# First norm of a chunk in 128x512 blocks, and the GLU's gate by one hyperbolic tangent

## The diff under test

The tiles of a prompt chunk are squared and added up as before, but the sums of four tiles go side by side into `acc1`, are summed over the partitions by one product, and get one root; multiplication, scale and shift then go by blocks of 128 channels by 512 frames, in the slots of the tables `MULT`, `SHIFT_ODD` and `SHIFT_EVEN`. For this the whole `x` of a chunk is resident, in two buffers in turn in place of a ring of three tiles, and the squares are written into the half of `hT` that isn't in use; the loads of `x` move accordingly. The gate is written as 1 + tanh(g/2), with half the `u_a` weights, so the sigmoid takes one ScalarE operation in place of three and the product on VectorE becomes a scalar_tensor_tensor. The diff, cut to its core:

```diff
--- before.py
+++ after.py
...
-    rstd = [z((128,), F32) for _ in range(2)]
+    acc1 = z((512,), F32)
+    rstd = [acc1[:, 0:128], acc1[:, 128:256]]
...
-    xring = [z((8, 128), F32) for _ in range(3)]
-    sqx = z((8, 128), F32)
+    xodd = z((4, 8, 128), F32)
...
+    xeven = qT32[:, :, 512:1024]
...
+    def xblock(j, k):
+
+        return xeven[:, k].rearrange("p (i t) -> p i t", i=4) if j == 2 else xodd[:, :, k, :]
+
+    def sqbuf(t):
+
+        half = hT[t // 4 % 2].rearrange("p a b -> p (a b)").bitcast(F32)[:, 1024 * (t % 2):1024 * (t % 2) + 1024]
...
-    def steps_of(j):
-
-        return ((3, 4, 6, 7), (3, 5, 6, 7), (4, 6, 7, 7)) if j == 0 else ((0, 2, 4, 5), (1, 3, 4, 5), (2, 4, 5, 6))
+    def squares_at(j):
+
+        return (4, 4, 5, 5) if j == 0 else (0, 1, 2, 3)
+
+    def sum_at(j):
+
+        return 6 if j == 0 else 4
+
+    MULT = [{(6, "end"): (0, 1), (7, "sum"): (2,), (7, "gain"): (3, 4), (7, "end"): (5, 6, 7)}] + 3 * [
+        {(4, "end"): (0, 1), (5, "sum"): (2,), (5, "gain"): (3,), (6, "sum"): (4,), (6, "gain"): (5,), (6, "end"): (6,),
+         (7, "sum"): (7,)}]
+    SHIFT_ODD = [{(7, "sum"): (1,), (7, "gain"): (3,), (7, "end"): (5, 7)}] + 3 * [
+        {(5, "gain"): (1,), (5, "end"): (3,), (6, "end"): (5,), (7, "gain"): (7,)}]
+    SHIFT_EVEN = [{(7, "k"): (0,), (7, "q"): (2,), (7, "end"): (4, 6)}] + 3 * [
+        {(5, "k"): (0,), (5, "q"): (2,), (6, "q"): (4,), (7, "k"): (6,)}]
...
@@ sync_program
-        load_x(4)
...
-        load_x(5)
+        for t in range(4, 8):
+            load_x(t)
...
-        load_x(6)
...
         for j in range(4):
-            order = ((None, 7), (0, None), (1, 8), (2, None), (None, 9), (3, 10)) if j == 0 else (
-                (None, 4 * j + 7), (None, 4 * j + 8), (0, 4 * j + 9), (1, 4 * j + 10), (2, None), (3, None))
-            for c, t in order:
-                if c is not None:
-                    store_kv(4 * j + c)
-                if t is not None and t <= 16:
+            if j in (1, 3):
+                e.wait_ge(*at("h_lo", j, 6))
+                e.wait_ge(*at("h_hi", j, 7))
+                for t in tiles_of[3] if j == 1 else (16,):
                     load_x(t)
+            for c in range(4):
+                store_kv(4 * j + c)
+                if j == 0 and c == 1:
+                    e.wait_ge(*at("xsq", 7))
+                    for t in tiles_of[2]:
+                        load_x(t)
...
@@ gpsimd_program, tree
+            out = v[:, 0] if t < 4 else acc1[:, 128 * (t % 4):128 * (t % 4) + R]
+            e.tensor_tensor(out=out, in0=v[:, 0], in1=v[:, 1], op=ALU.add).then_inc(*sig("pool.tree", t))
...
@@ scalar_program
+        def root1(j):
+            n = chunks[j][1]
+            e.wait_ge(*at("ns1", j))
+            e.activation(out=acc1[:, 0:n], in_=bank(7)[:, 0:n], func=AF.Ln, scale=1.0 / D, bias=eps_t).then_inc(
+                *sig("rstd_act.ln1", j))
+            e.wait_ge(*at("rstd_act.ln1", j))
+            e.activation(out=acc1[:, 0:n], in_=acc1[:, 0:n], func=AF.Exp, scale=-0.5).then_inc(*sig("rstd_act.r1", j))
+
+        def shift_even(j, s, slot):
+            for k in SHIFT_EVEN[j].get((s, slot), ()) if j < 3 else ():
+                e.wait_ge(*at("xn", j + 1, k))
+                e.activation(out=hT[(j + 1) % 2][:, k].rearrange("p (i t) -> p i t", i=4), in_=xblock(j + 1, k),
+                             func=AF.Identity, scale=A1[:, k, 0:1], bias=B1[:, k, 0:1]).then_inc(*sig("h_lo", j + 1, k))
...
         def glu(j, c):
...
-            e.activation(out=sgt[:, 0:n], in_=bank(b)[:, 0:n], func=AF.Exp, scale=-1.0).then_inc(*sig("glu_act.exp", j, c))
-            e.wait_ge(*at("glu_act.exp", j, c))
-            e.activation(out=sgt[:, 0:n], in_=sgt[:, 0:n], func=AF.Ln, bias=one_t).then_inc(*sig("glu_act.ln", j, c))
-            e.wait_ge(*at("glu_act.ln", j, c))
-            e.activation(out=sgt[:, 0:n], in_=sgt[:, 0:n], func=AF.Exp, scale=-1.0).then_inc(*sig("glu_act.sig", j, c))
+            e.activation(out=sgt[:, 0:n], in_=bank(b)[:, 0:n], func=AF.Tanh, scale=0.5).then_inc(*sig("glu_act", j, c))
...
-                        root(t, rstd[t % 2], sum_bank(t), "")
-                        modulate_lo(t, xbuf(t), hT[(j + 1) % 2][:, :, 128 * c:128 * c + 128], A1, B1, "")
...
                     head_square(i, 1)
+                    shift_even(j, s, "k")
                     head_root(i, 1)
                     head_square(i, 0)
+                    if s == sum_at(j) and nxt:
+                        root1(j + 1)
+                    shift_even(j, s, "q")
                     head_root(i, 0)
...
                     if s > 4:
                         heads_q(i - 1)
+                    shift_even(j, s, "end")
...
@@ vector_program
+        def multiply(j, s, slot):
+            for k in MULT[j].get((s, slot), ()) if j < 3 else ():
+                if k == 0:
+                    e.wait_ge(*at("rstd_act.r1", j + 1))
+                x = xblock(j + 1, k)
+                e.tensor_tensor(out=x, in0=x, in1=acc1.rearrange("p (i t) -> p i t", i=4), op=ALU.mult).then_inc(
+                    *sig("xn", j + 1, k))
+
+        def shift_odd(j, s, slot):
+            for k in SHIFT_ODD[j].get((s, slot), ()) if j < 3 else ():
+                e.wait_ge(*at("xn", j + 1, k))
+                e.tensor_scalar(out=hT[(j + 1) % 2][:, k].rearrange("p (i t) -> p i t", i=4), in0=xblock(j + 1, k),
+                                scalar1=A1[:, k, 0:1], scalar2=B1[:, k, 0:1], op0=ALU.mult, op1=ALU.add).then_inc(
+                    *sig("h_hi", j + 1, k))
...
-            e.tensor_copy(out=w_u[:, c], in_=wa32[c]).then_inc(*sig("w_u_cast", c))
+            e.tensor_scalar(out=w_u[:, c, :, 0:128], in0=wa32[c][:, :, 0:128], scalar1=0.5, scalar2=None,
+                            op0=ALU.mult).then_inc(*sig("w_u_cast", c))
+            e.tensor_copy(out=w_u[:, c, :, 128:256], in_=wa32[c][:, :, 128:256]).then_inc(*sig("w_u_cast", c))
...
-                for c, t in enumerate(nxt):
-                    if steps_of(j)[2][c] == s:
-                        times_root(t, xbuf(t), xbuf(t), rstd[t % 2], "")
-                        modulate_hi(t, xbuf(t), hT[(j + 1) % 2][:, :, 128 * c:128 * c + rows(t)], A1, B1, "")
...
-                        e.tensor_tensor(out=uT[:, s, 30 + t0:542 + t0], in0=pa, in1=sgt, op=ALU.mult).then_inc(
+                        e.scalar_tensor_tensor(out=uT[:, s, 30 + t0:542 + t0], in0=sgt, scalar=1.0, in1=pa,
+                                               op0=ALU.add, op1=ALU.mult).then_inc(
                             *sig("u", j, s))
...
@@ tensor_program
+        def norm_sum1(j):
+            n = chunks[j][1]
+            e.wait_ge(*at("aug_dve.cum", j - 1))
+            e.wait_ge(*at("pool.tree", tiles_of[j][-1]))
+            mm(bank(7)[:, 0:n], ones, acc1[:, 0:n], True, True).then_inc(*sig("ns1", j))
...
```

More of the change, by code:

```diff
@@ L178, in emit @@
     Ks = [z((NH, 70), BF16) for _ in range(2)]
+    w_f = z((64,), BF16)
     z = Zone(62976, 119296)
@@ L243, in xbuf @@
             return xpre[:, t]
-        return xring[(t - 4) % 3] if t < 16 else xring[0].rearrange("p a b -> p (a b)")[:, 0:512].rearrange(
-            "p (a b) -> p a b", a=8)
+        if t == 16:
+            return xS
+        return xeven[:, :, 128 * (t % 4):128 * (t % 4) + 128] if t // 4 == 2 else xodd[:, t % 4]
+    def xblock(j, k):
+        return xeven[:, k].rearrange("p (i t) -> p i t", i=4) if j == 2 else xodd[:, :, k, :]
+    def sqbuf(t):
+        half = hT[t // 4 % 2].rearrange("p a b -> p (a b)").bitcast(F32)[:, 1024 * (t % 2):1024 * (t % 2) + 1024]
+        return half.rearrange("p (a b) -> p a b", a=8) if t < 16 else half[:, 0:512].rearrange("p (a b) -> p a b", a=8)
     def bc_tok(m):
@@ L311, in sum_bank @@
     def sum_bank(t):
-        return 6 + t % 2 if t < 4 else 7 if t < 8 else (4, 5, 7, 7)[t % 4]
+        return 6 + t % 2 if t < 4 else 7
     def bank_of(*event):
@@ L476, in gpsimd_program, with tree @@
         e.dma_start(out=small_c, in_=I["small_c"]).then_inc(*sig("consts_b", by=16))
-        def tree(t, sq, sq_event, end):
+        def tree(t):
             R = rows(t)
[L480 to L486, removed]
+            v = sqbuf(t)
+            e.wait_ge(*at("xsq", t))
+            e.tensor_tensor(out=v[:, 0:4], in0=v[:, 0:4], in1=v[:, 4:8], op=ALU.add).then_inc(*sig("pool.t4", t))
+            e.wait_ge(*at("pool.t4", t))
+            e.tensor_tensor(out=v[:, 0:2], in0=v[:, 0:2], in1=v[:, 2:4], op=ALU.add).then_inc(*sig("pool.t2", t))
+            e.wait_ge(*at("pool.t2", t))
+            if t == 4:
+                e.wait_ge(*at("xr", 3))
+            elif t > 4 and t % 4 == 0:
+                e.wait_ge(*at(*(("xn", t // 4 - 1, 7))))
+            out = v[:, 0] if t < 4 else acc1[:, 128 * (t % 4):128 * (t % 4) + R]
+            e.tensor_tensor(out=out, in0=v[:, 0], in1=v[:, 1], op=ALU.add).then_inc(*sig("pool.tree", t))
         for t in range(4):
-            tree(t, sqx, "xsq", "")
+            tree(t)
         e.wait_ge(*at("consts_2"))
```

(95 more changed lines are left out.)

27 lines of the change are left out of this document (13 added, 14 removed).

## The computation

```python
h = _rmsnorm(x, norm1_g) * (1 + scale) + shift
z = h @ w_in
u_a, u_g, q, k, v, f = jnp.split(z, [...], axis=-1)      # 512, 512, 512, 512, 512, 8 columns
u = u_a * jax.nn.sigmoid(u_g)
q = _rmsnorm(q.reshape(b, t, N_HEADS, HEAD_DIM), q_norm_g)
k = _rmsnorm(k.reshape(b, t, N_HEADS, HEAD_DIM), k_norm_g)
v = v.reshape(b, t, N_HEADS, HEAD_DIM)
logf = jax.nn.log_sigmoid((f + b_f).astype(jnp.float32))
```

## The kernel as it stood

| what | value |
|---|---|
| time, median of 3 runs | 1125.09 us (1120.99 to 1127.11) |
| profiled execution, its own time | 1127.35 us |
| its span, slowest core (core 2) | 1125.8 us |
| spans of the 8 cores | 1114.8 to 1125.8 us |
| mean granted TensorE clock, by core | 0.944 to 0.957 |
| TensorE busy | 955.0 us (85% of the span) |
| ScalarE, VectorE, GpSimd busy | 433.3, 397.0, 227.7 us |

### Its profile

How to read it: one execution, slowest core, us unless ns; L and a number is a source line. 1 busy time by engine, 2 the same in 40 slices (tenths; PEclk the granted TensorE clock), 3 DMA queues, 4 the chain that set the end, 5 groups by cost and what they waited for, 6 DMA issues and landing times.

```text
span 1125.8 us, 20274 instructions; the slowest of 8 cores (1114.8 to 1125.8 us)
## 1 busy us (share of the span) xinstructions
PE 955.0 (85%) x7138; PEld 465.8 (41%) x7138; DVE 397.0 (35%) x747; ACT 433.3 (38%) x713; POOL 227.7 (20%) x302
## 2 busy tenths in 40 slices
PE   0358788888578779797698888999999999999998
PEld 0224334345344334344343344444444444444453
DVE  2665565654222652535235443222211222111111
ACT  2245666565345666677835552111111111000000
POOL 2225344534513232221042330000000000000000
PEclk9979889999689989898888999999999999999999
DMA  9885423122957457572984122454422220531311
GB/s 280 299 261 143 113 80 109 47 76 78 88 119 144 100 118 134 127 117 32 198 260 150 75 85 38 94 94 85 84 39 38 38 39 1 187 129 59 132 57 56
DMA packets 59475, 123.93 MB, mean 110 GB/s; under 512 B 21104, under 2 KB 33904, under 8 KB 55280
## 3 DMA queue, kind: packets, MB, share of 16 engines
q1 hardware_dynamic: 51600, 82.15, 24.2%
q0 software_dynamic: 7200, 36.29, 18.5%
q10 hardware_dynamic: 576, 4.19, 1.2%
HBM read 122.98 MB, written 26.33 MB: 133 GB/s over the span
## 4 chain that ended last, share of the span: by engine, by line
PE 54%; ACT 13%; SPq 9%; DVE 8%; issue 8%; DMA 4%; POOL 3%; ACTq 1%; DVEq 0%; POOLq 0%
PE ps L1317 54%; SPq L414 9%; DVE arena L1062 2%; POOL arena L633 2%; ACT arena L727 1%; DVE arena L925 1%; ACT arena L847 1%; ACT arena L673 1%; DMA arena<-xt 1%; DMA arena<-w_qk 1%; ACT arena L787 1%; ACT arena L691 1%; DMA arena<-w_ada 1%; ACT arena L736 1%; DVE arena L1229 1%
## 5 line engine op out<-in xcount | busy, mean ns | idle before, releaser
L1317 PE MATMUL ps<-arena 128*128 128x512 bf16 (+6 forms) x6802 | 935.1, 308 | 147.8 <-DVE arena L943 28.7
L1317 PEld LDWEIGHTS ps<-arena 128*128 128x128 bf16 (+1 forms) x6802 | 445.7, 101 | 629.4 <-issue 281.0
L787 ACT ACTIVATE arena<-ps 128x1024 bf16<-128x1024 f32 (+1 forms) x160 | 139.4, 893 | 86.0 <-PE ps L1317 84.4
L1243 DVE TENSOR_TENSOR arena<-ps,arena 128x512 bf16<-128x512 f32 (+1 forms) x110 | 63.9, 596 | 241.5 <-PE ps L1317 223.3
L859 ACT ACTIVATE arena<-ps 128x512 f32<-128x512 f32 (+1 forms) x110 | 57.2, 521 | 232.3 <-PE ps L1317 231.5
L1309 DVE SCALAR_TENSOR_TENSOR arena<-ps,arena 128x512 f32<-128x512 f32 x32 | 23.9, 751 | 127.7 <-PE ps L1317 117.6
L576 POOL DMA_DIRECT2D arena<-w_gu x11 | 5.8, 532 | 240.6 <-PE ps L1317 240.2
L633 POOL TENSOR_TENSOR arena<-arena 128x512 f32<-128x512 f32 x28 | 36.5, 1304 | 86.0 <-ACT arena L831 84.1
L507 POOL TENSOR_TENSOR arena<-arena 128x512 f32<-128x512 f32 (+1 forms) x34 | 35.4, 1042 | 84.3 <-ACT arena L739 84.3
L482 POOL TENSOR_TENSOR arena<-arena 128x512 f32<-128x512 f32 (+1 forms) x17 | 24.9, 1467 | 68.9 <-ACT arena L673 68.9
L1062 DVE TENSOR_REDUCE arena<-arena 128x8 f32<-128x512 f32 (+1 forms) x34 | 23.2, 683 | 34.2 <-ACT arena L727 34.2
(11 more groups left out here) (125 smaller groups left out, 515.8 us busy)
## 6 DMA issues: line engine op xcount, KB each, us to landing
arena<-xt SPq DMA_DIRECT2D x32, 512.0 KB, 9.7
arena<-w_gu POOLq DMA_DIRECT2D x11, 1024.0 KB, 9.2
arena<-arena SPq DMA_DIRECT2D x256, 33.8 KB, 3.9
arena<-w_ada POOLq DMA_DIRECT2D x16, 512.0 KB, 6.9
x_scratch<-arena SPq DMA_DIRECT2D x16, 512.0 KB, 4.6
arena<-x_scratch SPq DMA_DIRECT2D x16, 512.0 KB, 7.2
yp<-arena SPq DMA_DIRECT2D x32, 256.0 KB, 2.0
arena<-w_ada ACTq DMA_DIRECT2D x4, 1024.0 KB, 15.5
```

What stands on the lines that cost most here:

```text
L787: e.activation(out=PT[n % 3][:, 0:w], in_=bank(pair(n), 1024)[:, 0:w], func=AF.Exp).then_inc(*sig("pt", n))
L1243: e.tensor_tensor(out=hid(f, ci), in0=bank(bank_of("up", f, ci))[:, 0:n], in1=sil[k % 2][:, 0:n], op=ALU.mult).then_inc(*sig("hid", f, ci))
L1317: return e.matmul(out=out, lhsT=lhsT, rhs=rhs, start=start, stop=stop, skip_group_check=True)
```

## Expected

TensorE should pace the projections, but norm pieces in ScalarE's and VectorE's queues hold it up in chunks that normalise the next. Savings of 20 + 4 + 1 = 25 us give 1100 us, range 1091 to 1112.

## Timing with the edit

Run time stayed within half a per cent, down by 0.48%.

The changed kernel takes 1121.3 us (median of 20 runs) against 1126.0 us for the kernel before: a ratio of 0.9952 (95% interval 0.9942 to 0.9962), some 5 us faster. The medians are over all runs, the ratio is over the runs in which no die was in the slower state of lower clock. The forecast was 1100 us.

A forecast was written before the change was run, and what follows sets the result against it.

The forecast's parts named there:

- That the old norm costs each chunk some 15 us, by comparison with chunk 3: Projections, chunks 1 and 2: the norm of four tiles costs about 14 to 16 us, standing ahead of work that frees TensorE's banks.
- 45 to 46 us per chunk, 9 to 11 us saved twice: Projections, chunks 1 and 2: with the norm in blocks each takes 45 to 46 us, saving 9 to 11 us, twice.
- The 2 to 3 us of waiting for the last shift: Projections, chunk boundary: the last shift comes after the last tile's reductions, where TensorE waits some 2 to 3 us.
- Chunk 0 saves 6 and gives 2 back: Chunk 0: one block norm and the moved x load save 6 us; key and value stores queued behind x cost 2.
- The gate is worth little, its table loads are hidden: Gate: two operations fewer per block, mostly already hidden behind matmuls; two table loads a chunk, 1.28 us each, mostly hidden.
- The sample stage gains about 1 us: Sample chunk, a serial chain: the tangent gate gains about 1 us.
- Little is lost later: After the projections: little of the 25 us saved is lost, since attention waits for this stage.

## Review

### Why the direction was right and the size wrong

The forecast was 25 us saved, 1100 us. Measured were 5 us, outside the range of 1091 to 1112. The direction was right, though faster by over 0.5% had a chance of 0.93, and 0.48% (0.38 to 0.58) came.

The main cause: regrouping did remove the waits that it was meant to remove, but it put the last pieces of work behind other work in engines that run their programs in order, and the time went there. The norm in blocks shortens the two chunks during which it runs steadily by 14 us together. But the new home of `x` lets the sample load start only when chunk 3's own norm is done, and ScalarE's square of that tile stands ahead of the first gate; chunk 3 gave back 6.6 us (40.6 to 47.2). With only the sample's square moved three steps later, chunk 3 took 42.2 us and the kernel 1117.2 instead of 1121.3 us. Of the 20 us that are missing, chunk 3 is 6.6, chunks 1 and 2 are 5.9 (20 expected, 14.1 measured), chunk 0 is 4.1 (4 expected, nothing measured), the sample stage 2.1 (1 shorter expected, 1.1 longer measured), and 1.3 went behind attention's start. With three misplaced pieces moved in one kernel, the sample's square, the last block of chunks 1 and 2 and the block work of chunk 0, it took 1105.6 us.

Point by point:

- **That the old norm costs each chunk some 15 us, by comparison with chunk 3 (56.4 and 55.0 against 40.6 us).** Right as a reading. The waits for partial sums and for value copies, 17.6 us in the projections on one core, disappeared but for 0.5 us.
- **45 to 46 us per chunk, 9 to 11 us saved twice.** Mis-sized: 49.1 and 48.4 us, 7.5 and 6.6 us saved. The 2 to 3 us of waiting for the last shift were 4.6 us: it stands behind the last tile's key product too, not only behind its reductions. TensorE's rows of chunk 2 (core 1, 48.5 us) against those of chunk 3 before (core 2, 40.6 us) give the 7.9 us between them: 4.7 for the last shift, 0.9 for the heads of each of two tiles, 0.7 in the row with the sum of 512 columns, and 0.8 from the forget product to the transposes. The last is the clock, which the forecast left out: behind the wait stands a stretch at 0.63 of the full clock, in which 48 products take about 6.1 us and not 4.4, less the 0.9 us that TensorE used to wait for the heads there. With the norm's last block of 128 channels moved ahead of the last tile's work the wait was 1.7 us and the chunks took 46.2 and 45.8 us, close to the forecast value.
- **Chunk 0 saves 6 and gives 2 back.** Missed. Its first key matmul did come 2.3 us earlier (medians 80.9 and 78.6 us; one tile of `x` less is loaded ahead of the key weights, which no run tried alone), but the chunk took 2.4 us longer and ended where it did. The forecast counted the store queued behind 2 MB of `x` and not what stands behind the last tile's key and query products in VectorE's program, the first of which waits for that store: three multiplies and two shifts of the next chunk. TensorE waited 10.7 to 14.3 us, by core, for the last shift, where it had waited 4.5 to 4.6. With all of the blocks ahead of the last tile, chunk 0 ended 5.5 us earlier and the kernel took 1114.7 us.
- **Nothing was said of chunk 3.** This is the step that failed most: the sum had only terms for chunks in which the norm got shorter and held the fourth at its old length. The diff had the reason, a load that waits for chunk 3's own shifts (`h_lo` and `h_hi`) and a square of that tile at step 0, ahead of the first gate. Measured: ScalarE waited 6.9 us for the load, TensorE 3.3 us for the first gate, the low clock around that wait cost 1.9 us more (16 and 86 products in 23.3 us, against 102 in 21.4), and a wait of 1.2 us for the sample tile's own shift stands at the chunk's end.
- **The gate is worth little, its table loads are hidden.** Right. With the old gate put back the changed kernel took 1119.8 us, and with the new gate alone the kernel before took 1125.9 us, ratio 0.9999. By the Trainium skill, page "ScalarE: Activation LUTs", section "What ACT_TABLE_LOAD costs", a switch costs a load of about 1283 ns and a drain of about 1380 ns. The load agrees, 1283 ns; in this trace the load begins 0.02 us after the activation ahead of it ends and the gate starts 1.30 us after the load began (227.46 and 228.76 us), so no such drain shows.
- **The sample stage gains about 1 us.** Right for the gate and wrong for the stage, which took 18.8 us where it took 17.7. With the old gate put back in the changed kernel it took 20.0 us, so the gate is worth 1.2 us there. But the sample tile's multiply, scale and shift, 2.3 us of VectorE, now stand ahead of the last prompt tile's reductions, and TensorE waits 5.0 us for the heads ahead of its transposes where it waited 3.2. That wait is 5.0 us with either gate; the order of the pieces is read from the trace, and no run moved them. In the kernel before, the new gate alone changed nothing in this stage (17.8 us).
- **Little is lost later.** Right: from attention's start to the end it is 831.7 and 833.0 us.

The three misplacements account for most of the miss. With the sample's square later, that last block early and chunk 0's blocks early in one kernel, it took 1105.6 us, a ratio of 0.9819 (0.9798 to 0.9840) to the kernel before. So 20 of the 25 us forecast were there to be had, and had gone where the waits had been moved, not where the work was. The other 5 us are not in these three places.

### What to carry to other kernels

When work is regrouped into larger pieces, the total that was saved is the small question: ask for each boundary which piece comes last and what stands ahead of it in the same engine's program, since a wait that used to be spread over many short gaps can return as one long gap, with TensorE's low clock behind it. When a buffer ring is replaced by whole-chunk buffers, go through every load that used the ring, the odd last one too, and note when its buffer now comes free and which instruction of an in-order engine meets it first. And a gain upstream of such a load doesn't pass through: shortening two chunks by 5.5 us brought attention's start forward by 2.1, until the load's first reader was moved.

### What the runs showed of the hardware

A single GpSimd cast of 128x512 values, 0.61 us where no VectorE multiply ran beside it, took 7.29 us while VectorE ran eight multiplies and four shifts in one train (the kernel with the three moves together, timeline of core 7):

```profile
105.91 7.29 POOL L561 CAST arena<-arena 128x512 bf16<-128x512 f32 x1
106.46 4.89 DVE L962 TENSOR_TENSOR arena<-arena 128x512 f32<-128x512 f32 x8
```

Beside two multiplies the same cast took 2.31 us (core 1 of the changed kernel, at 105.81 us). The long one held nothing up: GpSimd's next instruction, at 115.0 us, waited for ScalarE. By the Trainium skill, page "GPSIMD Engine Reference", section "Specifications", the two engines share SBUF interfaces, with contention when a VectorE instruction has two SBUF inputs or runs in a 2-port mode. The rows agree for the multiplies, which have two SBUF inputs. But the cast ended at 113.20 us, 1.85 us after the last of them and during the four shifts (111.27 to 113.47 us), which have one; in which mode these ran, no view shows.

The clock's fall isn't the same from one chunk to the next. Behind equal waits of 1.68 us for the last shift the 48 products took 5.81 us in one chunk, at a granted clock of 0.71, and 4.41 us at 1.00 in the next of the same core (the same kernel, core 7):

```profile
159.87 5.81 PE L1370 MATMUL ps<-arena 128*128 128x8 bf16 x48 [1.68 <-DVE arena L968]
...
205.66 4.41 PE L1370 MATMUL ps<-arena 128*128 128x8 bf16 x48 [1.68 <-DVE arena L968]
...
211.52 1.05 PE L1448 MATMUL ps<-arena 128*70 128x128 bf16 x16 [1.45 <-DVE arena L1019]
```

The full clock bought nothing in the second: the transposes behind it waited 1.45 us for the heads and began 5.86 us after the product's start. On core 0 the same product took 5.98 us and the transposes began after 5.86 us as well (the modelled ends of two rows may overlap). There the low clock cost no time.
